# Expert weights in whole transfers of 2 MB instead of halves of 1 MB

### What is the reference?

```python
def first_block(...):
    for i in range(DEPTH):                      # 2 layers
        ...
        x = x + g1 * y_lat                      # attention or short convolution
        f_lat = _modulate(x, norm_ffn_g[i], sh2, sc2)
        ...
        y = _hier_moe(f_lat.reshape(B * S, D), *moe_args)
        x = x + g2 * y.reshape(B, S, D)
    return _rmsnorm(x, final_norm_g)

def _hier_moe(h, w_group, b_group, w_expert, b_expert, w_gate, w_up, w_down):
    ...
    def expert_block(args):
        xb, e = args
        return (jax.nn.silu(xb @ w_gate[e]) * (xb @ w_up[e])) @ w_down[e]
    ...
    return jax.ops.segment_sum(yp[dest] * w_s[:, None].astype(h.dtype), tok_s, num_segments=T)
```

### What was edited?

Experts 0 to 30 fetch gate, up and down as one transfer of 2 MB each, in this order, into the two areas of a slot. Each whole transfer waits until both areas are free, and both halves count as landed on the semaphore of the second area. TensorE's instructions, its order and its freeing of halves stay. The last expert's six halves come as before.

```diff
+    def pair_of(self, area):
+        assert area % 2 == 0
+        return self.slots[area // 2][:, 0:2 * HALF]
+
...
-    def fetch(self, e, w):
+    def take_area(self, w):
         ring = self.ring
         self.number, ring.half = ring.half, ring.half + 1
         self.area = self.number % (2 * RING)
         freed = ring.halves.get(self.area, ring.freed[self.area // 2])
         ring.halves[self.area] = (self.k.pe, ("half free", self.number))
         ring.wait_for(w, freed)
-        e.dma_start(self.view(), self.source).then_inc(*ring.half_landed[self.area].up(self.name))
+
+    def fetch(self, e, w):
+        self.take_area(w)
+        self.landing = self.ring.half_landed[self.area]
+        e.dma_start(self.view(), self.source).then_inc(*self.landing.up(self.name))
+
+    def fetch_with(self, other, e, w, source):
+        for half in (self, other):
+            half.take_area(w)
+            half.landing = self.ring.half_landed[self.area]
+        e.dma_start(self.ring.pair_of(self.area).rearrange("p (h n) -> p h n", h=2), source).then_inc(*self.landing.up(self.name))
+        self.landing.mark(other.name)
 
     def landed(self):
-        return self.ring.half_landed[self.area].at(self.name)
+        return self.landing.at(self.name)
...
-        for x in range(EXPERTS):
-            for pair in zip(self.gates[x], self.ups[x]):
-                for half in pair:
-                    half.fetch(e, w)
-            for half in self.downs[x]:
-                half.fetch(e, w)
+        for x in range(EXPERTS - 1):
+            for halves, source in ((self.gates[x], self.gate[x]), (self.ups[x], self.up[x])):
+                halves[0].fetch_with(halves[1], e, w, source.rearrange("p h j n -> p h (j n)"))
+            self.downs[x][0].fetch_with(self.downs[x][1], e, w, self.down[x].rearrange("p (h k) n -> p h (k n)", h=2))
+        last = EXPERTS - 1
+        for half in (*(half for pair in zip(self.gates[last], self.ups[last]) for half in pair), *self.downs[last]):
+            half.fetch(e, w)
```

### What did one profiled run look like?

One profiled execution on the slowest core, in us unless ns is written; L12 is line 12 of the kernel. 1 busy time (PEld: TensorE's weight loads), 2 busy tenths in 40 slices (PEclk: granted clock), 3 DMA queues, 4 the chain that ended last, 5 costly groups with the idle time before them and its releaser, 6 DMA issues.

```text
span 2185.8 us, 31108 instructions
## 1 busy us (share of the span) xinstructions
PE 2072.1 (95%) x13436; PEld 1473.1 (67%) x13436; DVE 1013.1 (46%) x1665; ACT 717.6 (33%) x1074; POOL 215.0 (10%) x186
## 2 busy tenths in 40 slices
PE   5999999999999899999999998998999999999998
PEld 3855744444444697444444445987899989999998
DVE  3533511111111465111111115888579856777983
ACT  4334211111111442111111105867555444445552
POOL 0000000000000000000000000015126400003540
PEclk9999999999999998999999999999999999999999
DMA  9688599999999657999999996444455554434652
GB/s 328 204 300 322 240 421 421 422 421 421 421 421 420 239 195 282 416 421 421 421 420 421 421 421 241 155 155 155 131 164 178 191 188 120 112 116 155 193 174 97
DMA packets 220047, 621.14 MB, mean 284 GB/s; under 512 B 20544, under 2 KB 110464, under 8 KB 170496
## 3 DMA queue, kind: packets, MB, share of 16 engines
q1 hardware_dynamic: 209760, 612.80, 73.0%
q10 hardware_dynamic: 10144, 6.27, 1.0%
HBM read 617.95 MB, written 1.08 MB: 283 GB/s over the span
## 4 chain that ended last, share of the span: by engine, by line
PE 78%; DMA 11%; DVE 6%; ACT 3%; SPq 1%; issue 1%; POOL 0%; DVEq 0%; ACTq 0%
PE bank L587 31%; PE bank L1356 16%; DMA ring<-in_moe_w_up 10%; PE bank L1365 8%; PE bank L1375 4%; PE bank L575 3%; PE bank L1335 3%; PE bank L374 2%; DVE ring_rounded L303 1%; PE bank L621 1%; ACT ring_rounded L297 1%; PE bank L622 1%; DMA ring<-in_mla_w_dq 1%; PE bank L571 1%; PE bank L627 1%; SPq L274 1%
## 5 line engine op out<-in xcount | busy, mean ns | idle before, releaser
L1356 PE MATMUL bank<-ring,arena 128*64 128x512 f32 x2048 | 454.3, 593 | 12.0 <-DMA ring<-in_moe_w_up 12.0
L587 PE MATMUL bank<-normed_rounded,ring_rounded 128*128 128x256 f32 x3424 | 417.1, 284 | 6.3 <-ACT normed_rounded L683 3.4
L587 PEld LDWEIGHTS bank<-normed_rounded,ring_rounded 128*128 128x128 f32 x3424 | 412.9, 190 | 8.3 <-issue 4.3
L1356 PEld LDWEIGHTS bank<-ring,arena 128*64 128x64 f32 x2048 | 149.3, 137 | 305.3 <-issue 304.5
L1699 DVE TENSOR_TENSOR arena<-arena,bank 64x512 f32<-64x512 f32 x64 | 43.6, 681 | 658.9 <-ACT arena L1519 658.9
L303 DVE TENSOR_TENSOR ring_rounded<-ring,ring_rounded 128x4096 fp32r<-128x4096 f32 (+2 forms) x64 | 277.9, 4343 | 102.2 <-ACT ring_rounded L297 101.8
L587 PE MATMUL bank<-arena_rounded,ring_rounded 128*128 128x256 f32 (+1 forms) x2384 | 304.2, 287 | 4.7 <-ACT arena_rounded L1959 2.5
L587 PEld LDWEIGHTS bank<-arena_rounded,ring_rounded 128*128 128x128 f32 x2384 | 292.3, 190 | 9.1 <-ACT arena_rounded L1959 3.3
L1365 PE MATMUL bank<-ring,arena 128*64 128x512 f32 x1024 | 233.9, 599 | 3.8 <-ACT arena L1526 3.8
L297 ACT ACTIVATE ring_rounded<-ring 128x4096 fp32r<-128x4096 f32 (+2 forms) x64 | 220.5, 3446 | 31.3 <-DMA ring<-in_ffn_w_down 31.3
L1519 ACT ACTIVATE arena<-bank 64x512 f32<-64x512 f32 x64 | 38.1, 596 | 441.2 <-PE bank L1356 441.2
(11 more groups left out here) (278 smaller groups left out, 2007.3 us busy)
## 6 DMA issues: line engine op xcount, KB each, us to landing
ring<-in_moe_w_gate SPq DMA_DIRECT2D x128, 1024.0 KB, 16.9
ring<-in_moe_w_up SPq DMA_DIRECT2D x128, 1024.0 KB, 19.0
ring<-in_moe_w_down SPq DMA_DIRECT2D x128, 1024.0 KB, 17.5
ring<-in_w_mod SPq DMA_DIRECT2D x24, 2048.0 KB, 11.4
ring<-in_ffn_w_up SPq DMA_DIRECT2D x44, 1024.0 KB, 6.7
ring<-in_ssm_w_in SPq DMA_DIRECT2D x12, 2048.0 KB, 8.6
ring<-in_ffn_w_down SPq DMA_DIRECT2D x10, 2048.0 KB, 8.0
ring<-in_conv_w_in SPq DMA_DIRECT2D x6, 2048.0 KB, 13.2
```

Source lines behind the costliest of these rows:

```text
L587: end = e.matmul(out, lhs.bitcast(F32R), rhs.bitcast(F32R), start=start and n == 0 and k == 0, stop=stop and n == 2 and k == n_k - 1)
L1356: ends[i] = e.matmul(bank[rows, :], xt[:, n * KD // 2 + j, :], weights[:, j, :], start=n == 0 and j == 0, stop=n == 1 and j == KD // 2 - 1)
```

### What were the times without the change?

| what | value |
|---|---|
| median of 3 runs | 2184.87 us (2184.24 to 2186.53) |
| the profiled execution: its own time, its span | 2187.6 us, 2185.8 us |
| TensorE matmul busy (PE) | 2072.1 us, 95% of the span |
| VectorE, ScalarE, GpSimd busy | 1013.1, 717.6, 215.0 us |
| gate, up and down transfers | 128 each, of 1 MB; 16.9, 19.0 and 17.5 us from issue to landing (median) |
| lines 1356, 1365, 1375, 1335 on PE | 454.3, 233.9, 127.9, 81.1 us |
| chain that ended last | PE 78%, DMA 11% (loads of up alone 10%), DVE 6%, ACT 3% |

### Did it help?

About level: a run takes 0.33% more time than it did.

The changed kernel takes 2194.33 us (median of 5 runs, 2191.74 to 2197.59) against 2185.24 us before (5 runs of the same comparison, 2184.24 to 2188.71): the medians lie 9.1 us apart. The estimated ratio is 1.0033, 95% interval 1.0022 to 1.0044, which on 2185 us is 7.2 us slower, between 4.8 and 9.6 us. The profiled execution of the changed kernel is its fastest one, 2191.74 us with a span of 2189.9 us.

The account below looks back on a forecast made before the run. The prediction took the stream of weights, at 421 GB/s without slack, to set each expert layer's end. It summed 2184.9 + 6.5 (start) + 4.6 (end) - 4 (rate) = 2192 us, 8 in 10 between 2184 and 2199.

Parts of the forecast that it names:

- Start: Start of each expert layer: first refill issued 3.4 us later; queue idles about 3 us, then 3.4 us; cost 6.5 us.
- the later ones just meet the queue: After the first refill of a layer, later refills just meet the queue; no cost beyond the 6.5 us.
- End: Expert 30's first gate/up half must await its last weight quarter; last half starts 2.3 us later per layer, 4.6 us.
- Rate: Weight stream: down's rows of 16 KB instead of 8 KB save 2.5 us per layer; 4 us taken of possible 5.
- the strongest way to the other side: Half as many transfers lift the whole stream to 430 GB/s, saving 10 us per layer; about 2176 us; faster 0.12.

### Why was the prediction right, and which terms were off?

Main cause. The change made the kernel slower (2194.33 against 2185.24 us; ratio 1.0033, 1.0022 to 1.0044, so 7.2 us) because gate and up come whole: with whole gate and up alone the ratio was 1.0049, 10.7 us slower (2198.45 against 2187.09 us), with whole down alone 0.9975, 5.5 us faster (2180.63 against 2187.09 us). A whole load waits for both halves of its space, so at the start of a layer, when the ring is full and no other load waits in the queue, it is issued 3.5 us later, half the time of an expert's gate and up; and at the end TensorE can't work on the first half of an expert while the second is still on its way.

The forecast was 2192 us, slower, from three terms: +6.5 us at the start, +4.6 us at the end, -4 us by the rate. Term by term:

- Start, forecast +6.5 us for both layers. Right. The first refill is issued 7.17 us after the first gate/up matmul where it was 3.67 us, 3.5 us later, and the queue runs dry where it had moved 421 GB/s. From the first gate/up matmul until expert 30's gate and up had landed, the two layers took 1.31 and 1.08 us more, although the faster stream saves about 2.1 us on that stretch (0.48% of 438 us); so the start cost about 6.6 us in all (an estimate). Two other comparisons lie on either side. With whole gate and up alone expert 30's weights were there 3.6 and 4.4 us later than before, 8.0 us together. When gate and up of the first ten experts came in halves again, they were there 2.61 and 2.74 us earlier than in the changed kernel, 5.35 us together, at the same time as with whole down alone (437.02 and 437.07 us after the first matmul), and the ratio fell from 1.0033 to 1.0010. The Trainium skill, "DMA: Bandwidth & Descriptors", section "Anatomy of one DMA — SWDGE (gpsimd) path", says that DMA engines don't wait on semaphores and that the issuing sequencer waits before it dispatches. The trace agrees, here on SyncE's queue, as the issue itself is the thing that moves, from 3.67 to 7.17 us.
- What the forecast had too simple there: it spoke of the first refill and said that the later ones just meet the queue. With halves for experts 0 and 2 alone nothing was won that the times can tell (2194.12 us): the queue ran dry at the refill for expert 3 instead (302 GB/s from 280 to 290). Every refill of the first experts is late. The reserve of issued loads grows only by the 0.55 us an expert by which the stream's 14.87 us are longer than TensorE's 14.32 us, so halves are needed until it has grown past 3.5 us: six or seven experts by this estimate, and ten were enough.
- End, forecast +2.3 us a layer. Right in kind, a little too large: from the landing of expert 30's gate and up to the last down it takes 23.61 and 23.60 us where it took 21.69 and 21.94 us, so 1.9 and 1.7 us, 3.6 us in all where 4.6 us were forecast. The forecast put it all on expert 30. With halves for expert 30 alone one layer was only 0.9 us shorter than in the changed kernel, since TensorE then still came late from expert 29, which had to land whole; the other was 0.5 us longer, which stays open. With all gates and ups in halves and down whole, the stretch took 21.82 and 21.30 us; how many of the last experts need halves for that, no run shows.
- Rate, forecast -4 us of a possible 5, by rows of 16 KB in down. Right: 7,936 packets fewer, 423 GB/s for 421, 0.48% more bytes in the same time, which on 438 us of a layer is 2.1 us, 4.2 us for both (an estimate). Kernels with and without whole down give a wider range for when expert 30's weights were there: 2.6 us earlier in both layers together where gate and up came in halves, 5.6 us where they came whole. In the first of these pairs whole down took back about 1 us in the first layer by its own late refill (381 GB/s from 280 to 290, against a mean of 423), a term that the forecast did not have. With whole gate and up alone, whose rows stay at 8 KB, the stream stayed at 421 GB/s with a third fewer transfers. So the strongest way to the other side, that half as many transfers would lift the whole stream to 430 GB/s, did not come. No run has longer rows with as many transfers as before; that the rows do it is what is left. The Trainium skill, "DMA: Bandwidth & Descriptors", section "Measured (HBM→SBUF, 128 partitions, SWDGE, issued from GpSimd)", has 341 GB/s for transfers of 1 MB and 425 for 16 MB and advises to batch to at least 1 MiB. Here, on SyncE's queue with several loads in flight, 1 MB already moved at 421, and the measurement decides.
- The sum. In the traces the two layers grew by 6.0 us (6.6 + 3.6 - 4.2, where the start is worked out as the remainder), the forecast had 7.1, the ratio says 7.2 us with an interval of 4.8 to 9.6 us. The layers account for most of it. That 7.1 and 7.2 lie so close is in part luck: the end was put 1 us too large, and 1.2 us of the ratio lie in neither layer. These 1.2 us, and why the medians lie 9.1 us apart, stay open: what lies outside the layers took 1265.3 us before and 1263.5 to 1269.9 us in the profiled runs of the other kernels, and single runs of one kernel lay up to 10.6 us apart. No run showed a cost of the change there.

### What carries over to other kernels?

Before loads are merged, look at when the space of the merged load becomes free and at how many loads wait in the queue at that moment: in this kernel a longer transfer cost its extra wait once per stage, at the start (3.5 us), and a part of the first half's work at the end (1.9 us), though the stream between is saturated. Merge where it makes contiguous rows longer and where the parts of the space come free close together (down alone, issued 1.8 us later: ratio 0.9975), and leave in parts what feeds the consumer's next step at the edges of a stage. To undo such a cost one refill was not enough; the parts are needed until enough issued loads wait in the queue (ten experts did, two did not).

### What did the runs show of the hardware?

Rows of 16 KB in a third of the bytes lifted a saturated stream only from 421 to 423 GB/s, and a third fewer transfers with the same rows not at all (421 GB/s). One late refill at the start of a stage moved to the next refill when it was mended, so that a kernel with the first refill at the old time was as slow as one without (ratios 1.0028 and 1.0033).
